# Stick-breaking pairs: the logits of a tile's two heads issued together, row halves alternating

### What does this kernel compute?

```python
def block(args):                       # 128 queries of every head
    qb, bi = args
    qpos = bi * Q_BLOCK + jnp.arange(Q_BLOCK)
    z = jnp.einsum('bhqd,bhkd->bhqk', qb, k, preferred_element_type=jnp.float32) * scale
    earlier = key_pos[None, :] < qpos[:, None]
    log_keep = jnp.where(earlier, jax.nn.log_sigmoid(-z), 0.0)
    between = lax.cumsum(log_keep, axis=3, reverse=True) - log_keep
    w = jnp.where(earlier, jnp.exp(jax.nn.log_sigmoid(z) + between), 0.0)
    return jnp.einsum('bhqk,bhkd->bhqd', w, v32)
...
h = h + hybrid_mixer(rmsnorm(h, ...), ...)
h = h + hierarchical_moe(rmsnorm(h, ...), ...)
```

### Which lines change?

At every even step the logits of both heads of tile s / 2 are issued together, instead of one head at every step. `logits_of_both` is in the kernel already and is used by the other two kinds; it is shown above. The matmuls and their operands are the same; their order, the step they stand in and the waits ahead of them are not: both heads' banks are waited for first, and `z_ready` is raised by two after the last matmul.

```diff
                 late(SB.first + p, -1)
                 wait_qk(SB, p)
                 for s in range(SB.units + 3):
-                    if s < SB.units:
-                        logits_of(SB, p, s)
+                    if s < SB.units and s % 2 == 0:
+                        logits_of_both(SB, p, s // 2)
                     late(SB.first + p, s)
                     if s == SB.units + 1:
                         transpose_next(SB, p)
```

### What does the profiler show before the change?

How to read it: one execution, slowest core, us unless ns; L and a number is a source line. 1 busy time by engine, 2 the same in 40 slices (tenths; PEclk the granted TensorE clock), 3 DMA queues, 4 the chain that set the end, 5 groups by cost and what they waited for, 6 DMA issues and landing times.

```text
span 1518.8 us, 21116 instructions
## 1 busy us (share of the span) xinstructions
PE 1312.4 (86%) x7148; PEld 1130.3 (74%) x7148; DVE 977.6 (64%) x1161; ACT 846.7 (56%) x1142; POOL 457.8 (30%) x458
## 2 busy tenths in 40 slices
PE   4889898988989898799927999999999999999970
PEld 4879897887878786688716878777778777777760
DVE  3356667355463535534375888888888888888855
ACT  4357576355363525412124777777777777777740
POOL 2410142344362520001001333334433333333420
PEclk9989999999999997999957999999999999999995
DMA  5210101020210002111134999999999999999948
GB/s 175 71 42 1 42 1 42 1 57 1 56 35 26 32 24 88 71 69 41 67 142 178 351 358 346 361 345 346 358 343 373 362 359 357 362 368 358 372 171 337
DMA packets 88019, 284.54 MB, mean 187 GB/s; under 512 B 14740, under 2 KB 39572, under 8 KB 70044
## 3 DMA queue, kind: packets, MB, share of 16 engines
q1 hardware_dynamic: 76588, 262.82, 47.9%
q0 software_dynamic: 10224, 16.80, 3.1%
q10 hardware_dynamic: 1152, 4.19, 0.7%
HBM read 277.46 MB, written 26.77 MB: 200 GB/s over the span
## 4 chain that ended last, share of the span: by engine, by line
PE 52%; DMA 15%; issue 11%; DVE 10%; ACT 10%; SPq 0%; DVEq 0%; POOLq 0%; POOL 0%; ACTq 0%
PE psum L576 40%; DMA arena<-in_expert_w_gate_dram 13%; PE psum L698 5%; ACT unit_hi_w L1131 4%; DVE xT_lo L1623 2%; PE psum L667 2%; ACT arena L980 2%; PE psum L680 2%; DVE unit_lo_w L1534 2%; PE psum L565 1%; ACT w_hi_r L909 1%; PE psum L788 1%; DMA arena<-in_expert_w_down_dram 1%; ACT arena L955 1%; DVE arena L1683 1%
## 5 line engine op out<-in xcount | busy, mean ns | idle before, releaser
L1534 DVE TENSOR_TENSOR unit_lo_w<-arena,unit_hi_w 128x2048 fp32r<-128x2048 f32 x210 | 478.4, 2289 | 116.5 <-ACT unit_hi_w L1131 115.8
L1131 ACT CAST unit_hi_w<-arena 128x2048 fp32r<-128x2048 f32 x210 | 401.4, 1913 | 156.5 <-DMA arena<-in_expert_w_down_dram 82.6
L576 PE MATMUL psum<-unit_hi_w,xT_hi 128*128 128x512 f32 x560 | 224.5, 401 | 36.1 <-DVE xT_lo L1623 33.7
L576 PE MATMUL psum<-unit_lo_w,xT_hi 128*128 128x512 f32 x560 | 220.8, 394 | 0.0
L576 PE MATMUL psum<-unit_hi_w,xT_lo 128*128 128x512 f32 x560 | 220.5, 394 | 0.0
L576 PE MATMUL psum<-w_hi_r,aT_hi 128*128 128x384 f32 x512 | 179.1, 350 | 16.4 <-DVE w_lo_r L400 10.1
L576 PE MATMUL psum<-w_hi_r,aT_lo 128*128 128x384 f32 x512 | 173.1, 338 | 0.0
L576 PE MATMUL psum<-w_lo_r,aT_hi 128*128 128x384 f32 x512 | 173.0, 338 | 0.0
L1833 POOL DMA_INDIRECT arena<-f_rows,tok_col x36 | 75.4, 2094 | 308.9 <-issue 281.6
L698 PE MATMUL psum<-arena 128*128 128x128 f32 x816 | 120.8, 295 | 39.7 <-ACT arena L955 38.0
L576 PEld LDWEIGHTS psum<-unit_hi_w,xT_hi 128*128 128x128 f32 x560 | 106.7, 191 | 64.8 <-issue 43.5
(11 more groups left out here) (208 smaller groups left out, 2344.9 us busy)
## 6 DMA issues: line engine op xcount, KB each, us to landing
arena<-in_expert_w_gate_dram SPq DMA_DIRECT2D x70, 1024.0 KB, 7.0
arena<-in_expert_w_up_dram SPq DMA_DIRECT2D x70, 1024.0 KB, 6.8
arena<-in_expert_w_down_dram SPq DMA_DIRECT2D x70, 1024.0 KB, 7.5
arena<-in_w_in_dram SPq DMA_DIRECT2D x17, 512.0 KB, 5.3
arena<-y_rows SPq DMA_DIRECT2D x8, 1024.0 KB, 10.2
arena<-in_x_dram SPq DMA_DIRECT2D x8, 512.0 KB, 6.5
w_out_in<-in_w_out_dram SPq DMA_DIRECT2D x1, 4096.0 KB, 13.2
arena<-in_x_dram SPq DMA_DIRECT2D x2, 2048.0 KB, 10.8
```

The costliest lines, as they stand in the source:

```text
L576: last = pe.matmul(out, lhs, rhs, start=start and n == 0, stop=stop and n == 3 * len(pairs) - 1)
L1131: act.copy(unit_hi_w[u][:, :, :], unit_in[u]).then_inc(unit_hi, 1)
L1534: dve.tensor_tensor(unit_lo_w[u][:, :, :], unit_in[u], unit_hi_w[u][:, :, :].bitcast(F32), ALU.subtract) \
```

### How fast was the old version?

| | us |
|---|---|
| median of 3 runs (1514.47 to 1519.05) | 1515.45 |
| profiled execution | 1520.57 |
| its span | 1518.8 |
| TensorE matmuls busy | 1312.4 (86%) |
| VectorE busy | 977.6 (64%) |
| ScalarE busy | 846.7 (56%) |
| from 88 to 152 us, in the first stick-breaking pair: TensorE busy | 64.00 of 64.00 |
| the same stretch: VectorE / ScalarE busy | 35.19 / 43.09 |

### Faster or slower?

The kernel now needs 1.9% more time.

The changed kernel takes 1548.64 us (1544.94 to 1550.63, 4 runs) against 1514.96 us before (1512.91 to 1519.05, 4 runs). The ratio is 1.0189 with a 95% interval of 1.0158 to 1.022, so it is slower by 24 to 33 us; the two medians lie 33.7 us apart. The prediction was 1527 us, with a range up to 1536.

The account below looks back on a forecast made before the run. In the stick-breaking pairs TensorE was taken as nearly always busy, with a chain through three engines behind it. Waits of some 11 us a pair, less some 5 saved, lose about 6, 12 for two: 1527 us, range 1518 to 1536.

Parts of the forecast that it names:

- a wait for the second head's banks: Stick-breaking pairs: a tile's first head also waits for the previous tile's second head; waits some 11 us a pair.
- The saved products, credited to the time: Stick-breaking pairs: each tile saves one head's products, estimated 0.3 to 1.5 us, about 7 us a pair; some 5 count.
- The waits of the narrower tiles: Stick-breaking pairs, narrower tiles: added waits for the second head before, estimated at 3 us.
- The waits of the wide tiles: First stick-breaking pair: products of tiles 6 and 7 start 3.0 and 5.6 us before the previous second head is freed.
- That the second heads start sooner and give some back: Stick-breaking pairs: second heads start a little sooner, regaining some wait, though ScalarE takes them in order behind a projection's copy.
- The rival of the prediction: Stick-breaking pairs: earlier second heads finish in time, waits under 2 us a tile, about 1510 us; chance of faster 0.10.

### Why was the prediction wrong?

The prediction named the right direction and the right mechanism of the cost, a wait for the second head's banks. Its size was off by far more than its range: 12 us were forecast, the medians lie 33.7 us apart, and by the interval of the ratio the loss is 24 to 33 us.

The main cause: the change puts a wait for the previous tile's second head ahead of the even step, one step sooner than it stood, and with both heads waiting together a tile's products and ScalarE passes no longer run under the scan of the head before. The wait for the subtraction that frees the banks rose from 2.5 to 36.0 us on TensorE's matmuls. With that one wait added to the unchanged kernel, and nothing moved, it took 1558.1 us against 1517.8.

- **The saved products, credited to the time: this step failed.** The forecast was that alternating the row halves makes two heads cost what one did, 1.25 us at 768 keys, and that of 7 us saved a pair some 5 would count. The first half came in: both heads of 768 keys take 1.26 us in the changed kernel. The second did not. Where TensorE stands at the release of the banks, saved matmuls only bring it there sooner, and the wait is longer by as much: between the first and the last tile of the two pairs the products now start 0.14 or 0.15 us behind the release, with one exception (tile 2 of the first pair), and their distance is set by the chain. So the 10 us credited to the two pairs for saved TensorE time did not reach the end. With the joint wait kept and the alternation taken out, the stage took 221.5 us instead of 213.2; these 8.3 us are a gain against serial products under the same joint wait, and not against the kernel before, where a head's chain started after its own 1.25 us.
- **The waits of the narrower tiles, mis-sized.** They were put at 3 us a pair without looking at their rows. The trace of the kernel before has them: at each tile, take how long after the next tile's first products the second head's banks were released. For tiles 0 to 4 that is 1.39, none, 0.58, 4.06 and 0.40 us in the first pair and 0, 0.09, 0.59, 1.14 and 2.53 in the second, so 6.4 and 4.4. With the two wide ones it comes to 15.1 and 13.0 us, 28.1 in all, and not 22.
- **The waits of the wide tiles, right, in part by luck.** Forecast 3.0 and 5.6 us ahead of tiles 6 and 7; measured 3.75 and 5.59 in the first pair, 3.74 and 5.60 in the second. Tile 7's agreement is closer than the reasoning: from tile 6's first products to the release it took 17.39 us and not the 16.78 of the old trace, and TensorE's work in between had changed by about as much.
- **That the second heads start sooner and give some back, right.** From a tile's first products to the second head's release it took 0.5 to 0.9 us less than before in five places (13.21 and 12.40 us for tile 5 of the second pair), 3.6 us in all.
- **The clock, left out.** After a wait ahead of tile 4 of 3.82 us and one ahead of tile 7 of 5.59 us, the granted clock in the stretches of 5 us around and behind them was 0.65, 0.67 and 0.59, 0.73; for tile 4 it had been 1.00 before the change. TensorE then runs in part at 1.2 GHz instead of 2.4, and the six pairs of matmuls of tile 7 take 2.86 us (158.70 to 161.56). With six of the waits filled by useless matmuls they take 1.57 us (155.74 to 157.31), the granted clock stayed at 1.00 in those stretches, and the stage took 207.1 us, 6.1 less; in the whole time this is not clear of the noise. In the changed kernel the lower clock about cancelled what the second heads gave back: in three places behind such waits the way to the release was 0.6 to 1.8 us longer, 3.1 us in all, and with the waits filled all three were shorter than before the change. The Trainium skill, in "TensorE: Matmul & The Clock Gate", Part 1, says that "the default state is throttled, and activity releases the throttle"; this trace agrees, with 0.65 around the wait ahead of tile 4 and 1.00 again in 120 to 125 us.

Together: 28.1 us of gaps that the old trace already shows, 1.7 mostly because the products now start 0.14 us behind each release, less 0.7 for the ways to the release, and 1.9 behind the last products of the two pairs, where the clock is lower. This is 31.0 us, as much as the stage grew. The sum is made of starts and ends in the two traces, so it has to close; what it shows is that saved products have no term of their own in it.

The rival of the prediction, that the second heads' earlier products would let their chains finish in time (1510 us), fell: its sign was waits under 2 us a tile, and those ahead of tiles 6 and 7 were 3.7 and 5.6 us. With the second head brought forward under a wait of its own and no alternation, the kernel took 1548.1 us. There the waits for the banks were shorter (22.9 us on the weight loads, against 38.8), but VectorE waited 36.8 us within the stage for transposes that stood behind the second head's wait in TensorE's queue, against 11.3 before.

What stays open is how the loss divides between the ring of one tile and the queues that pass a delay on. Putting the joint products behind the step's ready work left 1550.9 us, so that place within the step isn't the cure, but that run delayed the first head as well and can't separate the two.

### What carries over to other kernels?

Two buffers used in turn are a pipeline only while each is waited for by itself: an order that frees and fills both together saves its matmuls and puts the whole chain behind them in series. Before joining two such products, add up from the old trace, for every size and not only the widest, how long after the next products start the second buffer is released: here 28.1 us, of a loss of 31.0. Don't subtract the saved matmuls where the engine will stand at a release anyway. The same alternation sits in the differential and chunked pairs too, but its place here is another one: in the stick-breaking pairs the operation that frees the banks is the seventh of a chain, there it is the first. No run here measures what the alternation is worth in those pairs.

### What did the runs show of the hardware?

TensorE's clock fell inside a stage in which the engine was busy before and after. In the changed kernel's first pair, with idle times of 3.82 and 5.59 us, the granted clock of the 5 us behind them was 0.67 and 0.73. With 3.75 us ahead of tile 6 it was 0.72 in 140 to 145, and in the second pair, with 2.29 us ahead of tile 4, it was 0.66 in 220 to 225. Behind the idle time of 1.19 us at tile 5 of the first pair it stayed at 1.00, in the stretch shown here and in the next 5 us.

```profile
125.00:130.00 5.00, 3.81 (x32) 3.44 (x31) 2.97 (x3) 1.71 (x6) 0.54 (x2) 1.00 0.00 0
```

A wait of a few microseconds thus cost more than its length: it stretched the products and the projection behind it, and for tile 4 of the first pair the way to the next release was 15.78 us, against 13.26 with the waits filled.
